# Rows of three matmul operands placed 272 elements apart in place of 258, on an eight-core encoder layer

**Profiler page.** How to read it: one execution, slowest core, us unless ns; L and a number is a source line. 1 busy time by engine, 2 the same in 40 slices (tenths; PEclk the granted TensorE clock), 3 DMA queues, 4 the chain that set the end, 5 groups by cost and what they waited for, 6 DMA issues and landing times.

```text
span 499.4 us, 8948 instructions; the slowest of 8 cores (496.1 to 499.4 us)
## 1 busy us (share of the span) xinstructions
PE 477.8 (96%) x3502; PEld 460.5 (92%) x3502; DVE 276.3 (55%) x607; ACT 284.6 (57%) x487; POOL 293.1 (59%) x144
## 2 busy tenths in 40 slices
PE   2989999999999999999999999999999999999993
PEld 1868999999999999898989999999999999999992
DVE  0668664964857859154884647765565565400034
ACT  3747477546545533275873676766666666534343
POOL 0007515841457217448922888798888888898820
PEclk9998888888888888999999999999999999999997
DMA  8998992207723511120452555565555555576502
GB/s 208 277 320 258 286 334 91 80 1 207 250 86 106 219 45 43 42 75 0 117 198 87 169 184 197 167 211 171 187 193 173 185 191 175 168 213 205 171 1 84
DMA packets 24377, 79.59 MB, mean 159 GB/s; under 512 B 2928, under 2 KB 6416, under 8 KB 24080
## 3 DMA queue, kind: packets, MB, share of 16 engines
q1 hardware_dynamic: 24336, 79.02, 49.7%
HBM read 77.96 MB, written 1.05 MB: 158 GB/s over the span
## 4 chain that ended last, share of the span: by engine, by line
PE 85%; DVE 4%; ACT 3%; DMA 2%; issue 2%; SPq 2%; POOL 1%; DVEq 0%; ACTq 0%
PE psum L1402 61%; PE psum L1727 12%; PE psum L1450 7%; DMA st<-in_x_all 2%; PE psum L1420 2%; ACT prob L1266 1%; PE psum L1594 1%; PE psum L1630 1%; DVE prob L887 1%; SPq L474 1%; ACT w L1078 1%; DVE psum L975 1%; POOL w L545 0%; DVE hc L967 0%; SPq L501 0%
## 5 line engine op out<-in xcount | busy, mean ns | idle before, releaser
L545 POOL TENSOR_TENSOR w<-w_raw,w 128x1024 fp32r<-128x1024 f32 x106 | 253.5, 2402 | 157.3 <-ACT w L1078 157.1
L1078 ACT ACTIVATE w<-w_raw 128x1024 fp32r<-128x1024 f32 x107 | 113.4, 1061 | 107.1 <-PE psum L1402 70.2
L1402 PE MATMUL psum<-h,w 128*128 128x258 f32 x1056 | 127.0, 282 | 0.0
L1402 PEld LDWEIGHTS psum<-h,w 128*128 128x128 f32 x1056 | 126.7, 189 | 0.1
L1402 PE MATMUL psum<-hc,w 128*128 128x258 f32 (+1 forms) x696 | 92.7, 297 | 1.4 <-issue 1.2
L1402 PEld LDWEIGHTS psum<-hc,w 128*128 128x128 f32 x696 | 91.1, 208 | 2.6 <-issue 1.6
L1727 PE MATMUL psum<-hid,w 128*128 128x256 f32 x528 | 60.3, 276 | 0.4 <-DVE w L610 0.4
L1727 PEld LDWEIGHTS psum<-hid,w 128*128 128x128 f32 x528 | 60.0, 188 | 0.6 <-DVE w L610 0.6
L1402 PE MATMUL psum<-ho,w 128*128 128x480 f32 x192 | 46.2, 400 | 0.0
L1005 DVE TENSOR_TENSOR upf<-psum,rstd 128x258 f32<-128x258 f32 x44 | 18.7, 426 | 45.7 <-PE psum L1402 45.7
L1402 PEld LDWEIGHTS psum<-ho,w 128*128 128x128 f32 x192 | 38.5, 203 | 5.5 <-issue 0.5
(11 more groups left out here) (185 smaller groups left out, 591.1 us busy)
## 6 DMA issues: line engine op xcount, KB each, us to landing
w_raw<-in_weights SPq DMA_DIRECT2D x111, 512.0 KB, 4.3
st<-in_x_all SPq DMA_DIRECT2D x16, 512.0 KB, 14.7
bias<-in_bias SPq DMA_DIRECT2D x16, 220.0 KB, 2.6
comb<-in_x_outer SPq DMA_DIRECT2D x2, 960.0 KB, 8.3
w_early<-in_weights SPq DMA_DIRECT2D x3, 512.0 KB, 20.2
tab<-in_tab SPq DMA_DIRECT2D x1, 1040.0 KB, 10.9
gates<-in_x_own SPq DMA_DIRECT2D x4, 258.0 KB, 8.4
x<-in_x_own SPq DMA_DIRECT2D x1, 1032.0 KB, 5.1
```

What stands on the lines that cost most here:

```text
L545: G.tensor_tensor(place(s, 1), source(s), f32(place(s, 0)), ALU.subtract).then_inc(w_tail, 1)
L1078: nc.scalar.activation(place(s, 0), source(s), ACT.Copy).then_inc(w_head, 1)
L1402: last = mm(dst, left(x, k), right(z, k), start=start and n == 0 and (x, z) == SPLIT[0], stop=stop and n == len(ks) - 1 and (x, z) == SPLI ...
```

**Timings so far.**

- Time, median of 3 runs: 499.7 us (499.12 to 499.85)
- Profiled execution, own time: 501.15 us
- Its span, slowest core (3); all cores: 499.4 us; 496.1 to 499.4 us
- TensorE matmuls, busy: 477.8 us, 96%, x3502
- Weight loads on TensorE: 460.5 us, 92%
- VectorE / ScalarE / GpSimd busy: 276.3 / 284.6 / 293.1 us
- Mean granted TensorE clock, core 3: 0.933
- Chain that ended last: TensorE 85%, VectorE 4%, ScalarE 3%, DMA 2%

**Computes.**

```python
h = rms_norm(x, norm1_g)
u_f, q, k, v, g = split(h @ w_in)                 # 1024 -> 512, 512, 512, 512, 2048
g = sigmoid(g.reshape(b, s, 2, 1024) + b_gate)
a_branch = fourier_mix(u_f) @ w_fa                # real 2-D DFT over positions and group channels
n_branch = neighbourhood_attention(q, k, v, rpb) @ w_nb
x = x + (g[:, :, 0] * a_branch + g[:, :, 1] * n_branch) @ w_out
h2 = rms_norm(x, norm2_g)
val, gate = split(depthwise_conv3(h2 @ w_up))     # 1024 -> 2 x 2816
x = x + (silu(gate) * val) @ w_down               # 2816 -> 1024
return rms_norm(x, final_g)
```

**Patch.** The tiles `hc` (split own tokens), `h2` (the second norm's tokens) and `at` (results of the position transform) are allocated with rows of 272 elements, of which the first 258 are used through the same shape as before. Two small fillers are added: 8 elements ahead of `st` and `at`, and 16 elements (64 bytes) ahead of `ho` and `v`, which moves the outer tokens by 64 bytes. What is computed, moved and waited for is as before; tiles allocated after the larger ones lie further on.

```diff
+ROW = 272
...
-        hc = alloc(whole, "hc", [P, 2, KD, HALO], F32R)
+        hc = alloc(whole, "hc", [P, 2, KD, ROW], F32R)[:, :, :, 0:HALO]
...
             rot = alloc(ctx, "rot", [P, 2, HALO])
+            alloc(ctx, "at_room", [P, KD])
...
-                at = alloc(c2, "at", [P, 2, 2, KD, HALO], F32R)
+                at = alloc(c2, "at", [P, 2, 2, KD, ROW], F32R)[:, :, :, :, 0:HALO]
...
             kT = alloc(ctx, "kT", [P, HEADS, WINDOW], F32R)
+            alloc(ctx, "line_room", [P, P // KD])
             with ExitStack() as c2:
                 ho = alloc(c2, "ho", [P, 2, KD, OUTER], F32R)
...
-            h2 = alloc(ctx, "h2", [P, 2, KD, HALO], F32R)
+            h2 = alloc(ctx, "h2", [P, 2, KD, ROW], F32R)[:, :, :, 0:HALO]
```

**Outcome.** The kernel needs nearly the same time, 0.37% more.

The changed kernel takes 501.26 us (median) where the kernel before takes 499.70 us beside it on the same chip: ratio 1.0037, 95% interval 1.0022 to 1.0052. It is slower by 0.4%, 1.6 us between the medians and 1.8 us by the ratio of like executions. For all that follows: in most executions a core's TensorE has either one stretch of some 160 us at a mean granted clock of 0.81 of its upper level, 2.4 GHz, or none (then 484 to 487 us for the kernel), and in a few of 511 to 542 us some cores have more of it, so numbers are compared at one clock only.

The account below looks back on a forecast made before the run. TensorE, busy for 96% of the span, was taken to bound the kernel. Gains of 5.8, 1.3 and 0.5 us summed to 7.6 us, taken as 7: 492.7 us, range 488.0 to 499.8 us.

Parts of the forecast that it names:

- The main step: Up projection: misaligned rows slow its 1056 matmuls against the down projection's; alignment gains about 5.5 ns each, 5.8 us.
- The output projection, 1.3 us of gain: Output projection: reads split own tokens at 122 ns each; aligned rows gain about 7 ns x 192 = 1.3 us.
- Little at the clock of 0.81: Position transform's results: matmuls took 133.9 ns where 258 columns at that clock need 132.7, so little is left to gain.
- 0.5 us from own and outer tokens in the values and keys: Key and value projections: matmuls on the own and outer tokens may add 0.5 us of gain.
- The way to no gain: TensorE: 16-column groups make 258 columns cost 17 whatever the alignment, 113.3 against 106.7 ns; time stays about 499.5 us; chance 0.19.
- Slower only if the clock falls a second time: TensorE: denser work makes the clock fall again after 200 us, giving about 503 us; chance of slower 0.07.

**Why the prediction was wrong.**

The forecast was a gain of 7 us to 492.7 us; the kernel got slower, 501.26 against 499.70 us. The cause is 432 matmuls of the down projection, which the change does not address: they took 48.99 us before and 50.90 us after, 1.91 us more, on every core. That stage has two steady pitches (distances between the starts of successive matmuls) at the full clock, 113.3 and 117.8 ns for 256 columns, and what TensorE runs just ahead decides which it is in. With 0.5 us more in the projections of values and keys this makes up the 2.4 us by which the median core at full clock got longer (480.6 to 483.0 us).

- *The main step, that the up projection's 120.3 ns against the down projection's 114.2 ns measures misaligned rows, so that alignment gives 5.8 us.* This is where it failed. With aligned rows the 1056 matmuls took 126.9 us, before 127.0; by their starts they lie 119.7 ns apart in both. The down projection was no yardstick, since it ran at the lower of its two pitches, 113.3 ns by its starts (the 112.4 read from a window counted matmuls that reach over its edges); at the upper one, 117.8 ns and 0.8 for two more columns, it comes within 1.1 ns of 119.7. Alignment alone, measured at 256 columns, is worth 0.8 ns (118.3 with rows of 1088 bytes, 119.1 with rows of 1032), and at the 258 columns that the kernel uses nothing.
- *The output projection, 1.3 us of gain.* It came to 0.06 us (24.21 to 24.15 us for its last 174 matmuls and the 24 behind them). Its mean of 122 ns had been read as misalignment too, but the median distance was 120 ns before and after; four longer distances, of 203 to 506 ns before and 210 to 489 ns after, raise the mean.
- *Little at the clock of 0.81.* Held: the matmuls on the position transform's results took 26.2 us in both.
- *0.5 us from own and outer tokens in the values and keys.* Wrong in sign. At the full clock the outer tokens' 192 matmuls took 43.2 us in their old place (kernel before with the hidden activations moved) and 43.5 us in the new one, with the own tokens' wider rows (changed kernel, hidden activations put back); the own tokens' 24.3 and 24.5 us. The outer tokens moved by 960 bytes and not by 64: 896 come from the wider rows of the own tokens ahead of them, 64 from the filler. Which of these changes costs the time was not separated.
- *The way to no gain, that the engine takes 16-column groups and 258 columns cost 17.* Right that nothing was gained, wrong in why: by it 256 aligned columns would take 106.7 ns against 113.3, and in this stage they took 118.3 against 119.7.
- *Slower only if the clock falls a second time.* It did not; the windows of both stages show granted clock 1.00, the upper level of 2.4 GHz. The loss came with the clock unchanged, a way that the forecast had no term for.

How the cause was told from its rival, the new address of the hidden activations. With the change kept and these activations put back to their place within 2048 bytes, the 432 matmuls stayed at 50.90 us and the kernel at 501.59 us against 499.54. With the kernel before and only these activations moved to their new address, they took 48.99 us and the kernel 499.43 us. With the changed kernel's layout, and one extra matmul of 16 columns (and its weight load) ahead of the third unit, the 48 matmuls ahead of it ran at 117.8 ns and the 384 behind it settled at 113.3, and the stage took 49.42 us with the extra one. With the changed layout and only fewer columns used in the later units of the up projection, it took 48.97 us. The rhythm of the up projection did change with the rows: its distances between starts, 114 to 125 ns before and 113 to 129 after, nearly repeated every 48 matmuls before and every 24 after, at the same mean of 119.7. That the rhythm is what decides is argued from this and not shown by itself: with fewer columns the distances nearly repeated every 12 matmuls, and the faster pitch followed.

On the spacing of matmuls the Trainium skill, "TensorE: Matmul & The Clock Gate", section "Back-to-back issue gap", gives columns / 2.4 + 2.5 ns for one matmul alone, and for a stream of weight loads and matmuls a spacing that both set, which at many columns lies below the formula (131 ns for 512 columns). The formula makes 109.2 ns of 256 columns and 202.5 of 480; this case measured 113.3 or 117.8, and 216.2 or 218.0. So at 480 columns the measured spacing lies above the formula and not below it, and the measurement decides; what part of it the weight loads have, no run here shows.

What stays open: by what mechanism a stream of weight loads and matmuls holds one of two pitches, why the up projection with the wider rows leads to the slower one on all cores, and why the up projection itself shows a single pitch near 120 ns. The measurements show that it is so, not how.

**What to carry to other kernels.**

Two stages of a kernel are no control for each other: before a difference of 6 ns for each matmul is put down to layout, vary the layout of one stage alone, or look whether the supposed control has one speed at all. When a stream of equal matmuls is slower with nothing waiting and the clock unchanged, list the starts of single matmuls on all cores and behind every stall; if both speeds occur at the same addresses, a small disturbance ahead of the stream tells a state of the pipeline from a property of the data's place. A layout change that is neutral where it acts can still cost time in the next stage.

**What the runs showed that was not expected.**

- A steady pitch survives for hundreds of matmuls: 113.3 ns (pattern 113, 114, 113, which is 272 cycles of 2.4 GHz) or 117.8 ns, with no change over 432 matmuls. One matmul of 16 columns with its weight load, or a wait of 0.3 to 0.4 us for a weight, can change it. The shorter last stretch of 78 matmuls took 9.14 or 9.47 us, varying from core to core within one execution:

```profile
464.24 9.47 PE psum L1730 x78
...
478.60 9.14 PE psum L1730 x78
```

The two lines are of the changed kernel, cores 0 and 3.
- In the up projection a start 4 bytes past a multiple of 64 cost 2.8 ns for each 256-column matmul (121.1 against 118.3), and rows that begin at the eight multiples of 8 bytes in turn cost 0.8 ns (119.1).
- Matmuls on the outer tokens, 480 columns, ran 218.0 ns apart at the full clock with the changed layout in place of 216.2. At the mean clock of 0.81 the distances of one matmul with 256 and one with 480 columns add up to 379.5 ns in either layout, where the columns alone need 736/(0.81 x 2.4) = 378.6: at the lower mean clock the difference between the layouts is not there. The groups at full clock, core 0, with the layout of before and then the changed one:

```profile
L1403 PE MATMUL psum<-ho,w 128*128 128x480 f32 x192 | 43.2, 380 | 0.0
...
L1406 PE MATMUL psum<-ho,w 128*128 128x480 f32 x192 | 43.5, 382 | 0.0
```

- The stretch at 0.81 is not there on all cores. In the profiled execution of the changed kernel four cores had it and took 498.1 to 498.9 us, four did not and took 480.9 to 484.2:

```profile
core 1: 483.3 us, clock 0.990
core 2: 498.9 us, clock 0.932
```
